# A two-column product of ones ahead of each up-projection unit of a float32 decoder layer

## The diff under test

Ahead of the eight products of each of the 48 up-projection units stands one product of the 128x128 matrix of ones with its own first two columns, in fp32r. It is written to two columns (384 and 385) of the PSUM bank that the unit will use, beside the 130 columns that are read. Nothing reads it. It comes after the unit's waits for its PSUM bank and for its weight slab.

```diff
--- before.py
+++ after.py
@@ -55,6 +55,8 @@
 FFN_LAG = 3
 
 LOW_BY_GPSIMD = 768
+
+REST_AT = 384
 
 LAST_ROW = 96
 
@@ -1473,6 +1475,12 @@
                 e.matmul(psum[:, DOWN_BANK + a, b:b + P], h2[:, m, T - OUT:T], ident[:, :], start=b == 0, stop=False,
                          is_transpose=True, skip_group_check=True)
 
+            def rest(bank):
+
+                one_pass = ones[:, :].bitcast(f32r)
+                e.matmul(bank[:, REST_AT:REST_AT + 2], one_pass, one_pass[:, 0:2], start=True, stop=True,
+                         skip_group_check=True)
+
             def up_proj(j):
                 if j == 0:
                     e.wait_ge(hn2_done, KC)
@@ -1485,6 +1493,7 @@
                 normed = hn2 if j < UNNORMED else hn2_normed
                 for which in range(2):
                     w = slab_of(("up", which * FC + j))
+                    rest(psum[:, UP_BANKS[j % 3] + which, :])
                     for k in range(KC):
                         last = e.matmul(psum[:, UP_BANKS[j % 3] + which, 0:T], w[:, k, :], normed[:, k, :], start=k == 0,
                                         stop=k == KC - 1)
```

## The program it belongs to

```python
def gated_conv_mlp(x, w_up, dw_w, dw_b, w_down):
    u = x @ w_up                        # 1024 -> 2 * 3072
    u = causal_dwconv(u, dw_w, dw_b)    # 3 taps
    gate, val = jnp.split(u, 2, axis=-1)
    return (jax.nn.gelu(gate) * val) @ w_down

def reference(...):
    ...
    h = h + mixed @ w_o[i]
    h = h + gated_conv_mlp(rms_norm(h, norm2[i]), w_up[i], ffn_dw_w[i], ffn_dw_b[i], w_down[i])
    return rms_norm(h, final_norm)[:, N_META:]
```

## The kernel as it stood

| what | value |
|---|---|
| time, median of 3 runs | 370.52 us (370.35 to 370.57) |
| span of the profiled execution, slowest core | 360.2 us (the cores: 355.7 to 360.2 us) |
| mean granted TensorE clock, cores 0 to 3 / 4 to 7 | 0.941 / 0.951 |
| TensorE matmul busy | 352.2 us, 98% |
| TensorE weight load busy | 333.3 us, 93% |
| VectorE / ScalarE / GpSimd busy | 177.9 / 152.5 / 86.9 us |
| chain that ended last | PE 94%, DMA 3% |
| largest line in that chain | L1489 (up-projection), 26% |

### Its profile

One profiled execution on the slowest core, in us unless ns is written; L12 is line 12 of the kernel. 1 busy time (PEld: TensorE's weight loads), 2 busy tenths in 40 slices (PEclk: granted clock), 3 DMA queues, 4 the chain that ended last, 5 costly groups with the idle time before them and its releaser, 6 DMA issues.

```text
span 360.2 us, 6212 instructions; the slowest of 8 cores (355.7 to 360.2 us)
## 1 busy us (share of the span) xinstructions
PE 352.2 (98%) x2498; PEld 333.3 (93%) x2498; DVE 177.9 (49%) x391; ACT 152.5 (42%) x279; POOL 86.9 (24%) x75
## 2 busy tenths in 40 slices
PE   7899999999999999999999999999999999999994
PEld 7899999999999988888887999999999999999993
DVE  1375799997623323544435721366434434434442
ACT  1245644203224826554553013676444444444434
POOL 3020552303432201000000212164342342342320
PEclk9998999988999999999999989988988988988999
DMA  6999998673456225333202999987999998880001
GB/s 164 316 342 321 348 308 282 178 241 112 118 174 217 77 75 214 120 119 116 61 0 51 270 319 350 373 296 261 307 311 272 291 318 254 291 304 3 0 3 58
DMA packets 20765, 74.16 MB, mean 206 GB/s; under 512 B 2304, under 2 KB 2560, under 8 KB 20352
## 3 DMA queue, kind: packets, MB, share of 16 engines
q1 hardware_dynamic: 20592, 73.50, 63.1%
q10 hardware_dynamic: 144, 0.26, 0.2%
HBM read 73.22 MB, written 0.52 MB: 205 GB/s over the span
## 4 chain that ended last, share of the span: by engine, by line
PE 94%; DMA 3%; SPq 1%; ACT 1%; issue 0%; DVE 0%; ACTq 0%
PE psum L1489 26%; PE psum L1271 16%; PE psum L1238 9%; PE psum L1239 8%; PE psum L1240 8%; PE psum L1465 4%; PE psum L1508 3%; PE psum L1510 3%; PE psum L1514 3%; DMA raw<-weights 3%; PE psum L1404 2%; PE psum L1316 2%; PE psum L1438 2%; PE psum L1390 1%; PE psum L1426 1%; SPq L616 1%
## 5 line engine op out<-in xcount | busy, mean ns | idle before, releaser
L1489 PEld LDWEIGHTS psum<-hn_normed,raw 128*128 128x128 f32 x672 | 84.9, 204 | 1.7
L1489 PE MATMUL psum<-hn_normed,raw 128*128 128x130 f32 x672 | 85.1, 289 | 0.0
L601 POOL TENSOR_TENSOR slab_lo<-raw,slab_hi 128x768 fp32r<-128x768 f32 x24 | 43.5, 1814 | 74.6 <-ACT slab_hi L880 74.6
L1271 PE MATMUL psum<-xg,raw 128*128 128x130 f32 (+2 forms) x368 | 48.4, 288 | 1.7 <-DMA raw<-weights 1.7
L1271 PEld LDWEIGHTS psum<-xg,raw 128*128 128x128 f32 x368 | 46.1, 198 | 2.6 <-DMA raw<-weights 2.5
L1200 DVE SCALAR_TENSOR_TENSOR acc<-psum,cols,acc 128x128 f32<-128x128 f32 x48 | 16.8, 351 | 54.7 <-ACT acc L911 54.7
L911 ACT ACTIVATE acc<-psum,cols 128x128 f32<-128x128 f32 x48 | 19.3, 452 | 37.5 <-PE psum L1489 37.3
L1238 PE MATMUL psum<-x_hi,wk_hi 128*128 128x256 f32 (+1 forms) x80 | 25.5, 319 | 0.0
L880 ACT ACTIVATE slab_hi<-raw 128x1024 fp32r<-128x1024 f32 x24 | 24.9, 1041 | 0.0
L1239 PE MATMUL psum<-x_lo,wk_hi 128*128 128x256 f32 (+1 forms) x80 | 24.6, 308 | 0.0
L1240 PE MATMUL psum<-x_hi,wk_lo 128*128 128x256 f32 (+1 forms) x80 | 24.6, 308 | 0.0
(11 more groups left out here) (199 smaller groups left out, 662.5 us busy)
## 6 DMA issues: line engine op xcount, KB each, us to landing
raw<-weights SPq DMA_DIRECT2D x114, 512.0 KB, 6.4
early_raw<-weights SPq DMA_DIRECT2D x13, 512.0 KB, 14.2
x_past<-x_past SPq DMA_DIRECT2D x2, 1024.0 KB, 16.6
raw<-weights SPq DMA_DIRECT2D x6, 256.0 KB, 7.8
x_past<-x_past SPq DMA_DIRECT2D x1, 1088.0 KB, 19.7
final_g<-final_norm SPq DMA_DIRECT2D x1, 512.0 KB, 6.6
x_past<-x_past SPq DMA_DIRECT2D x1, 384.0 KB, 11.0
own_block<-x_own SPq DMA_DIRECT2D x1, 324.0 KB, 3.6
```

Of the source, the lines that this page charges most:

```text
L601: e.tensor_tensor(slab_lo[j % SPLITS][:, part], raw_of(("down", j))[:, :, :].rearrange("p k n -> p (k n)")[:, part], slab_hi[j % SPLITS][: ...
L1271: last = e.matmul(psum[:, unit_bank(u), 0:TC - t0], w[:, k, :], xg[:, k, t0:TC], start=k == 0, stop=k == KC - 1)
L1489: last = e.matmul(psum[:, UP_BANKS[j % 3] + which, 0:T], w[:, k, :], normed[:, k, :], start=k == 0, stop=k == KC - 1)
```

## On the chip

The edit cost 1.5% of the run time.

The changed kernel takes 375.88 us (375.81 to 376.25, 5 runs) against 370.52 us (370.35 to 370.81, 5 runs): ratio 1.0147, 95% interval [1.0131, 1.0164], or 5.4 us slower. A time is therefore compared only with one of its own chip: "the first chip" is that of this result, "the second" and "the third" are the others. On the second chip the cores 4 to 7 stood at a lower clock than the cores 0 to 3 in every execution of every kernel, so there both sides of a comparison are taken in that condition.

What follows compares the result with a forecast made beforehand. From about 218 us to the end the prediction took TensorE to bound the kernel. 48 products add 5.8 us (376.3 us), half of which comes back through the clock: 373.2 us, range 367.5 to 377.0 us.

Steps and rivals of the forecast that it cites:

- The charge per product: Up-projection on TensorE: each of 48 products leaves the unit's first weight load open, about 0.12 us each, 5.8 us in all.
- half of it comes back: From about 218 us on: less time at clock 0.81 was taken to return half of the products' 5.8 us, hence 373.2 us.
- The mechanism behind the give-back: Up-projection units of about 2.6 us: nearly idle multipliers for 0.12 us lighten the load by 4%, so time at 0.81 could shrink.
- the way to the other side: Stage of some 130 us, half at 0.81: clock stays at 1.00, saving about 9 us against 5.8 us spent, ending at 367 us.
- the case that nothing comes back: Whole 5.8 us of the 48 up-projection products stays on TensorE's path, with no return through the clock: 376.3 us.

## Afterwards

### Why the prediction missed the size though not the sign

**The charge per product was right.** The prediction took 0.12 us a product, 5.8 us in all, because the first weight load of the unit cannot hide under two columns. Measured: 129 to 134 ns at a granted clock of 0.81 and 111 ns at 1.00. With the product's own weights cut from 128 to 16 columns, or its matmul widened from 2 to 128, the spacing of the instructions stayed the same (three instructions in 400 ns at 0.81, against two in 266 ns without it), so neither its own load nor its own columns is what costs. The open piece is the next unit's load. In the kernel before, where no matmul holds the loads back, the next load starts 107 to 109 ns after one of 128 columns and 15 ns after one of 16, so a load of 128 columns takes a place of that length. 130 columns of float32 matmul take about as long (111 ns), so each product costs one whole place in the row. The Trainium skill, "TensorE: Matmul & The Clock Gate", section "LDWEIGHTS (loading the stationary operand)", gives a load as its columns over 1.2 in ns, which makes 107 ns for 128 columns as an estimate; the 107 to 109 ns at full clock agree with it.

**The step that failed is "half of it comes back".** The prediction saw the clock of the kernel before alternate between 1.00 and 0.81 and let 2.9 of 5.8 us come back, for 373.2 us. The result is 375.88 us. At 0.81 the 48 products cost about 24 x 0.134 + 24 x 0.129 = 6.3 us (5.3 us at full clock, the rest because they too run at 0.81); 5.4 us were measured, so at most 0.9 us came back, in place of 2.9 us. The main cause of the slowdown is that charge, paid nearly in full: 48 places on a TensorE that has no idle time, with no clock gained for them. On the slow cores of the changed kernel 136.6 of the 139.8 us of the up-projection stage stood at 0.81.

**Why nothing came back: the profile that was read was not of the condition that was timed.** Its span was 360.2 us beside a time of 370.52 us, 10.3 us apart. In every other execution of either kernel the slowest core's span lies 1.7 to 1.9 us below the time (374.1 and 375.84 us; 360.8 and 362.62 us). On another chip the unchanged kernel before took 361.68 us and showed that very profile: 60.4 us of the stage at 0.81, in four stretches. By that distance of some 1.7 us the timed executions of 370.52 us had a slowest span near 368.8 us. Take from it the 223.3 us up to the first up-projection matmul and the 11.0 us behind the last one, as in the changed kernel's trace, and the stage took 134.5 us. For comparison: over three chips the stage took 114.1 us at full clock, 0.111 us more for each product and 0.149 us more for each microsecond spent at 0.81; that holds within 0.3 us on all 88 cores traced, two of which set the figures. Without products and with all but 3 us of it at 0.81 that makes 133.5 us; the 1.0 us up to 134.5 us, and with it the 0.9 us above, stays unexplained. Had the kernel before alternated there as in the profile that was read, its stage would have taken 123 us, and the products with an unbroken 0.81 would have made it 16.8 us slower and not 5.4 us. So the kernel before most likely stood at 0.81 throughout its MLP as well. No trace of it in that condition exists, so this is worked out and not shown.

**The mechanism behind the give-back is real, but its size belongs to the chip.** On the chip where the kernel before takes 361.68 us the products cut the time at 0.81 from 60.4 to 15.1 us; 6.7 us came back for 5.3 us spent and the kernels tied (ratio 0.9994 [0.9975, 1.0013]). That is nearly the way to the other side that the prediction named, a clock at 1.00 through the whole stage and 9 us back for 5.8 us. On the chip where it takes 383 us the time at 0.81 on the four cores of the slower die fell by 12 to 31 us with one product a unit, in the executions that were traced: from 120.4 to 107.5 us on core 4 and from 123.8 to 93.0 us on core 6, which is 1.9 and 4.6 us back for 5.3. The mean clock of these cores over all executions rose from 0.875 to 0.883, which I estimate (the missing share of the clock times the span, over the 0.1875 missing at the lower level) at 14 us less at 0.81 and 2.1 us back. In time one product a unit cost 3.0 us there (382.65 to 385.66) and two cost 5.7 us (388.39). So half came near on this chip, all came back on the one of 361.7 us, and next to nothing on the one that was timed for the result. That added products shorten the stretches at 0.81 is shown on two chips; that they do so because they leave the multipliers idle was not tested apart.

**The range held, the middle did not.** 375.88 us lies within 367.5 to 377.0 us, near the 376.3 us that the prediction gave for the case that nothing comes back. Part of that nearness is luck: its charge of 5.8 us was for a mixture of clocks, and at 0.81 the products cost 6.3 us, of which the unexplained 0.9 us has to be taken off. The case itself deserved to be the likeliest one: the 10 us between span and time spoke against taking a clock pattern from that profile.

### What to carry to other kernels

A filler matmul between units that already run load beside matmul cost one full weight load here, with 2 columns or 128 and with 16 or 128 columns of weights of its own; judge it as one more instruction of the row, not by its columns. What it gives back through the clock depends on the chip and cores it runs on, here from about nothing through some 40% to all of it, so a tuning of this kind has to be timed on several. Before a clock pattern goes into a sum, compare the span of the profiled execution with the measured time: where they are further apart than usual, the pattern is not that of the timed runs.

### What the runs showed of the hardware that was not expected

- One program had three patterns of granted clock. The chip of the result, changed kernel, core 3: 1.00 from 5.0 to 199.6 us of the span, then 0.81 without a break up to 359.9 us. The chip on which the kernel before takes 383 us, slower die: 119 to 124 us of the up-projection at 0.81 without products. The chip on which it takes 361.7 us: stretches of 15.1 us on cores 0 to 3 and of 7 to 12 us on cores 4 to 7, with 1.00 between them.
- The clock went by pairs of cores. In all eleven profiles the cores 0 and 1 have the same stretches at 0.81, equal to 1 ns in length, and so have 2 and 3, 4 and 5, and 6 and 7; two pairs of one die often differ. In one execution of the changed kernel the cores 4 and 5 stood at 0.81 for 160.9 us while the cores 6 and 7 were never at 0.81 and finished at 349.9 and 350.1 us against 373.9 and 372.7 us.
- The level was 0.8125 in every trace. On the chip of the result it held for 160 us; on the one of 361.7 us the clock returned to 1.00 after 15.1 us with TensorE as busy as before. The Trainium skill, "TensorE: Matmul & The Clock Gate", section "Seeing it yourself", tells of a peak-current limit that takes a whole die to 13/16 of the clock and holds it while the load lasts. The level agrees, the holding agrees on the first of these chips and not on the other, and the whole die does not agree, as the pairs above show.
- Between two chips the kernel before differs by 21 us (361.68 and 382.65 us), four times what the change costs.
